# Mixers take h without rstd: VectorE multiplies rstd into each product, means and spread inside the first tile pair

**Profiler page.** One profiled execution on the slowest core, in us unless ns is written; L12 is line 12 of the kernel. 1 busy time (PEld: TensorE's weight loads), 2 busy tenths in 40 slices (PEclk: granted clock), 3 DMA queues, 4 the chain that ended last, 5 costly groups with the idle time before them and its releaser, 6 DMA issues.

```text
span 3505.9 us, 54254 instructions
## 1 busy us (share of the span) xinstructions
PE 3420.9 (98%) x20190; PEld 2965.9 (85%) x20190; DVE 1669.8 (48%) x2649; ACT 1171.2 (33%) x1986; POOL 1348.9 (38%) x530
## 2 busy tenths in 40 slices
PE   7999999989999999999999989999999999999999
PEld 6998999989989898788877768888888878878887
DVE  5476524434765246632446664245433534734242
ACT  2465323324653233222235432122222234322122
POOL 3313444422134444344432224444444434344443
PEclk9999999999999999999999999999999999999999
DMA  3212332322123333232321113333233332233333
GB/s 108 73 44 61 90 96 85 94 64 72 43 63 92 92 90 97 78 102 88 101 79 55 55 55 96 96 92 99 86 100 90 100 93 84 84 90 94 92 96 96
DMA packets 561405, 294.92 MB, mean 84 GB/s; under 512 B 10727, under 2 KB 560230, under 8 KB 561142
## 3 DMA queue, kind: packets, MB, share of 16 engines
q1 hardware_dynamic: 560084, 291.33, 28.3%
q0 software_dynamic: 768, 1.11, 0.1%
q10 hardware_dynamic: 418, 0.62, 0.1%
HBM read 290.93 MB, written 2.10 MB: 84 GB/s over the span
## 4 chain that ended last, share of the span: by engine, by line
PE 61%; issue 29%; POOL 7%; DVE 2%; ACT 1%; POOLq 0%; DMA 0%; SPq 0%; DVEq 0%; ACTq 0%
PE big L2202 51%; POOL wlow L752 7%; PE big L2635 3%; PE big L2243 2%; PE misc L2256 1%; PE misc L2267 0%; PE misc L2689 0%; PE misc L2293 0%; PE misc L2799 0%; PE big L2723 0%; ACT whigh L776 0%; DVE fresh L1492 0%; PE misc L2307 0%; DVE acc L1411 0%; DMA load_xin<-in_x 0%
## 5 line engine op out<-in xcount | busy, mean ns | idle before, releaser
L752 POOL TENSOR_TENSOR wlow<-raw,whigh 128x1024 fp32r<-128x1024 f32 (+1 forms) x508 | 1338.7, 2635 | 2140.1 <-ACT whigh L776 2140.1
L776 ACT CAST whigh<-raw 128x1024 fp32r<-128x1024 f32 (+1 forms) x508 | 563.5, 1109 | 1907.4 <-PE big L2202 1776.9
L2202 PE MATMUL big<-ffn_x2l,whigh 128*128 128x264 f32 (+2 forms) x2016 | 539.1, 322 | 0.0
L2202 PE MATMUL big<-ffn_x2h,whigh 128*128 128x264 f32 (+2 forms) x2016 | 536.8, 320 | 2.1 <-DVE ffn_zg L1594 2.1
L2202 PE MATMUL big<-ffn_x2h,wlow 128*128 128x264 f32 (+2 forms) x2016 | 536.5, 320 | 0.0
L2202 PE MATMUL big<-xhigh,whigh 128*128 128x512 f32 (+1 forms) x1680 | 525.4, 350 | 0.0
L2202 PE MATMUL big<-xlow,whigh 128*128 128x512 f32 (+1 forms) x1680 | 518.2, 346 | 0.0
L2202 PE MATMUL big<-xhigh,wlow 128*128 128x512 f32 (+1 forms) x1680 | 516.0, 344 | 0.0
L2202 PE MATMUL big<-ffn_hidl,whigh 128*128 128x512 f32 (+1 forms) x1232 | 419.8, 364 | 0.0
L2202 PE MATMUL big<-ffn_hidh,wlow 128*128 128x512 f32 (+1 forms) x1232 | 418.7, 363 | 0.0
L2202 PE MATMUL big<-ffn_hidh,whigh 128*128 128x512 f32 (+1 forms) x1232 | 417.6, 362 | 0.0
(11 more groups left out here) (408 smaller groups left out, 4077.3 us busy)
## 6 DMA issues: line engine op xcount, KB each, us to landing
raw<-in_ffn_w_gate_up SPq DMA_DIRECT2D x176, 512.0 KB, 3.8
raw<-in_ffn_w_down SPq DMA_DIRECT2D x96, 704.0 KB, 4.4
raw<-in_ffn_w_up SPq DMA_DIRECT2D x88, 512.0 KB, 3.8
raw<-in_w_in SPq DMA_DIRECT2D x52, 512.0 KB, 3.9
raw<-in_gmlp_w_in SPq DMA_DIRECT2D x32, 512.0 KB, 4.0
raw<-in_attn_w_in SPq DMA_DIRECT2D x24, 512.0 KB, 3.7
raw<-in_w_out SPq DMA_DIRECT2D x16, 512.0 KB, 3.5
raw<-in_gmlp_w_out SPq DMA_DIRECT2D x16, 512.0 KB, 3.6
```

Of the source, the lines that this page charges most:

```text
L752: eng.tensor_tensor(wlow[:, at0:at0 + n], raw[:, at0:at0 + n], whigh[:, at0:at0 + n].bitcast(F32), ALU.subtract).then_inc(slab_split, 1)
L776: eng.copy(whigh[:, at0:at0 + w], raw[:, at0:at0 + w]).then_inc(high_rounded, 1)
L2202: mm = eng.matmul(wide(big, slot, T)[:, c:c + n], w[:, (s * KC + k) * P:(s * KC + k + 1) * P], x[:, (x0 + k) * width + c:(x0 + k) * width ...
```

**Starting point.**

| what | us |
|---|---|
| median of the runs | 3508.4 |
| profiled execution, its span | 3505.9 |
| PE busy in it | 3420.9 (98%) |
| DVE, ACT, POOL busy | 1669.8, 1171.2, 1348.9 |
| first mixer: means start, first matmul of the pair, first matmul after the pair | 31.63, 42.45, 57.16 |
| first mixer: ten matmuls of the means, ten of the spread | 2.29, 2.50 |
| second mixer: means start, first matmul of the pair, first matmul after the pair | 731.75, 741.51, 756.22 |
| all waits of PE on DVE for rcol, two mixers | 4.8 |
| `fresh` (h times gain times rstd) on DVE, 16 times | 0.769 each |
| a product times rstd on DVE, 128x528, in the feed-forward phases | 0.704 each |
| copy of a mixer tile on ACT, 128x528 | 0.59 each |

**Task.**

```python
def rmsnorm(x, g):
    y = xf * lax.rsqrt(jnp.mean(xf * xf, axis=-1, keepdims=True) + EPS)
    return (y * g.astype(jnp.float32)).astype(x.dtype)

def hybrid_mixer(h, w_in, ...):
    proj = jnp.einsum('btd,dc->btc', h, w_in)
    hq, hf, hi, hg, rq, rk, rv, rg, lx, ly = jnp.split(proj, IN_SPLITS, axis=-1)
    ...
    merged = jnp.concatenate([o_hg, o_ret, o_lru], axis=-1)
    return jnp.einsum('btc,cd->btd', merged, w_out)

for l in range(DEPTH):
    h = h + hybrid_mixer(rmsnorm(h, norm_mix_g[l]), w_in[l], ...)
    h = h + conv_glu_ffn(rmsnorm(h, norm_ffn_g[l]), ...)
```

**Patch.** The two mixers get the same kind of operand as the other phases. ScalarE writes `xhigh` as `h` times gain and VectorE the remainder `xlow`, in the second mixer piece by piece as the residual of the phase before is formed, in the first one behind the loading of `h`. The norm's means and spread move into the first pair. Each of the 24 input tiles now leaves PSUM by a VectorE product with `rstd` (`scale(i)`), and ScalarE's sigmoids, silus and the start of the convolution read the tile from SBUF afterwards. The small parameters of the first mixer are computed in four parts between the first four `scale` calls. One buffer of the output stage moves from `rstd` to `lr`, as `rstd` now stays in use.

```diff
-        rtmp, rsqr, htok = acc, sqr, (acc, rstd)
+        rtmp, rsqr, htok = acc, sqr, (acc, lr)
...
+            if ph[0] == "mix":
+                gain_of[n], x_of[n] = ("norm_mix_g", ph[1]), (xhigh, xlow)
...
             high_of(0)
-            high_of(1)
+            eng.wait_ge(par_ready, NROW_TILES)
+            for k in range(KD):
+                if k == KD // 2:
+                    high_of(1)
+                eng.activation(c1(xhigh, k), hc(k), ACT.Identity, scale=gain(0, k)).then_inc(xhigh_ready, 1)
...
-                def begin(i):
+                def ahead(i):
                     high_of(s0 + i + 2)
-                    eng.wait_ge(slab_done, s0 + i + 1)
...
-                    if TILE_HF <= i < TILE_HQ:
-                        f = i - TILE_HF
-                        eng.activation(c1(logf, f), src, ACT.Sigmoid)
-                        leave(eng.activation(c1(kk, f), src, ACT.Sigmoid, scale=-1.0), i)
...
+                def forget_sigmoids(i):
+
+                    tile_wait(TILE_HF + i)
+                    eng.activation(c1(logf, i), c1(kk, i), ACT.Sigmoid)
+                    eng.activation(c1(kk, i), c1(kk, i), ACT.Sigmoid, scale=-1.0).then_inc(hf_ready.sem, 1)
...
-                for k in range(KD):
-                    split_fresh(n, q0 + k, c1(xhigh, k))
...
             eng.wait_ge(par_ready, NROW_TILES)
+            for k in range(KD):
+                low_of(0, k, T1)
...
+                def scale(i):
+
+                    eng.wait_ge(slab_done, s0 + i + 1)
...
+                    eng.tensor_tensor(dst, wide(big, i % 2, T1), rstd[:, 0:T1], ALU.mult).then_inc(tile_out[i % 2], 1)
...
+                for i in range(4):
+                    if n == 0:
+                        small_parameters(i)
+                    scale(i)
...
-                first_pair(first, t0, T1, q0)
+                first_pair(first, t0, T1, q0, n=n)
...
-                    if n not in x_of:
-                        norm_means(n)
-                        norm_spread(n)
```

More of the change, by code:

```diff
@@ L495, in build @@
             fills += KD
-            unfresh[n] = (KD * sum(p[0] in ("cffn", "ffn") for p in plan[:n]) + 4 * sum(p[0] == "mix" for p in plan[:n])
+            unfresh[n] = (KD * sum(p[0] in ("cffn", "ffn") for p in plan[:n])
+                          + (KD + 4) * sum(p[0] == "mix" for p in plan[:n])
                           + KD * sum(p[0] in ("attn", "gmlp") for p in plan[:n + 1]))
@@ L551, in build @@
         logf_ready = Signal(sem("logf_ready"), [(l,) for l in L2])
+        hf_ready = Signal(sem("hf_ready"), [(l, i) for l in L2 for i in range(HH)])
+        hq_ready = Signal(sem("hq_ready"), [(l, i) for l in L2 for i in range(HH)])
         decay_ready = Signal(sem("decay_ready"), [x for x in steps if x[2] >= 2])
@@ L904, in mix, with tile_wait, query_silu, conv_start @@
                 s0, t0, q0 = first.base, tile_of[n], fill_of[n]
-                def begin(i):
+                def ahead(i):
                     high_of(s0 + i + 2)
-                    eng.wait_ge(slab_done, s0 + i + 1)
[L910 to L915, removed]
-                    if TILE_HF <= i < TILE_HQ:
-                        f = i - TILE_HF
-                        eng.activation(c1(logf, f), src, ACT.Sigmoid)
-                        leave(eng.activation(c1(kk, f), src, ACT.Sigmoid, scale=-1.0), i)
[L920 to L929, removed]
+                def tile_wait(i):
+                    eng.wait_ge(tile_out[i % 2], (t0 + i) // 2 + 1)
+                def forget_sigmoids(i):
+                    tile_wait(TILE_HF + i)
+                    eng.activation(c1(logf, i), c1(kk, i), ACT.Sigmoid)
+                    eng.activation(c1(kk, i), c1(kk, i), ACT.Sigmoid, scale=-1.0).then_inc(hf_ready.sem, 1)
+                def query_silu(i):
+                    tile_wait(TILE_HQ + i)
+                    eng.activation(c1(q, i), c1(q, i), ACT.Silu).then_inc(hq_ready.sem, 1)
+                def conv_start(p):
+                    tile_wait(TILE_LX + p)
+                    eng.activation(c1(cv, p), lx[:, p * XP + TAPS - 1:(p + 1) * XP], ACT.Identity,
+                                   bias=pcol("lru_conv_b", l, p), scale=pcol("lru_conv_w", l, 2 * (TAPS - 1) + p)
+                                   ).then_inc(cv_start.sem, 1)
                 def exps(u, part):
@@ L1033, in ret_copy @@
                              misc[:, at0:at0 + 2 * P].rearrange("p (i t) -> p i t", i=2)[:, :, 0:w]).then_inc(ro_ready.sem, 1)
-                def tile_wait(i):
-                    eng.wait_ge(tile_out[i % 2], (t0 + i) // 2 + 1)
-                for k in range(KD):
-                    split_fresh(n, q0 + k, c1(xhigh, k))
                 for i in range(6):
@@ L1044, in mix @@
                         eng.copy(rvtok[:, 256:1280], misc[:, 256:1280]).then_inc(rvtok_ready.sem, 1)
-                    tile(i)
+                        conv_start(0)
+                    ahead(i)
                     if n == 0 and i < len(SMALL_EXPS):
@@ L1049, in mix @@
                         eng.activation(sm(dst, cols), sm(src, cols), ACT.Exp).then_inc(small_act, 1)
[L1051 to L1055, removed]
+                conv_start(1)
                 eng.wait_ge(rkturned.sem, rkturned.at(l))
@@ L1058, in mix @@
                 eng.copy(rktok[:, P:5 * P], misc[:, 1280 + P:1280 + 5 * P]).then_inc(rktok_ready.sem, 1)
-                tile(6)
+                ahead(6)
+                forget_sigmoids(0)
                 gate_sigmoid(0)
-                tile(7)
+                ahead(7)
+                forget_sigmoids(1)
                 gate_sigmoid(1)
-                tile(8)
-                tile(9)
+                ahead(8)
+                forget_sigmoids(2)
+                ahead(9)
+                forget_sigmoids(3)
                 for p in range(2):
@@ L1070, in mix @@
                 for i in range(10, 14):
-                    tile(i)
+                    ahead(i)
+                    if i > 10:
+                        query_silu(i - 11)
                     ret_copy(i - 9)
+                query_silu(3)
                 for p in range(2):
@@ L1079, in mix @@
                 ins.then_inc(logf_ready.sem, 1)
-                tile(14)
+                ahead(14)
                 for p in range(2):
@@ L1083, in mix @@
                     eng.activation(c1(rsqr, p), c1(ro, p), ACT.Square).then_inc(rsq.sem, 1)
-                tile(15)
                 exps(0, 0)
                 exps(0, 1)
-                tile(16)
+                ahead(15)
+                ahead(16)
                 exps(1, 0)
-                tile(17)
+                ahead(17)
                 tokens(0)
@@ L1099, in mix @@
                         exps(u + 2, 0)
-                    if u == 2:
-                        eng.wait_ge(lru_step.sem, lru_step.at(l, 1, 5))
                     if u < LAST - 1:
-                        tile(18 + u)
+                        ahead(18 + u)
                     else:
                         eng.wait_ge(slab_done, s0 + MIX_TILES)
-                        leave(eng.copy(c1(hg_gate, HH - 1), wide(big, 1, T1)), MIX_TILES - 1)
                         for j in range(4):
@@ L1109, in mix @@
                         high_of(s0 + MIX_TILES + 1)
+                    if u == 1:
+                        eng.wait_ge(lru_step.sem, lru_step.at(l, 1, 5))
                     out_copy(u)
@@ L1323, in _ @@
                     continue
-                T = norm_T[norm_of[n]]
-                for k in range(KD if n not in x_of else 0):
-                    split_fresh(n, fill_of[n] + k, c1(xhigh, k, T))
                 {"cffn": ffn, "ffn": ffn, "attn": attn, "gmlp": gmlp}[ph[0]](n, ph)
@@ L1338, in link, with small_parameters @@
                 eng.wait_ge(small_step, step[0])
-            def small_parameters():
+            def small_parameters(part):
                 lg = [par[:, COL[("hg_lb_logits", l, 0)]:COL[("hg_lb_logits", l, 0)] + 4] for l in L2]
@@ L1343, in small_parameters @@
                 mx = sm(S_TMP + 8, 4)
[L1345 to L1358, removed]
                 lam = small[:, S_TMP + 16:S_TMP + 20]
@@ L1364, in small_parameters @@
                 z2 = sm(S_TMP + 4, 4)
[L1365 to L1393, removed]
-                assert step[0] == SMALL_AT[2], step[0]
-                eng.wait_ge(small_act, 3)
@@ L1396, in small_parameters @@
-                fg, f1 = (par[:, COL[key]:COL[key] + KD] for key in (("final_norm_g", None, 0), ("ffn1_norm_2", 0, 0)))
-                link(eng.tensor_tensor(sm(S_FG, KD), fg, f1, ALU.mult))
-                link(eng.tensor_tensor(sm(S_NLAM), sm(S_TMP + 13), sm(S_TMP + 12), ALU.subtract))
-                link(eng.tensor_scalar(sm(S_NLAM), sm(S_NLAM), LAM_INIT, None, ALU.subtract))
+                if part == 0:
+                    link(eng.tensor_tensor(mx, lg[0], lg[1], ALU.max))
+                    link(eng.tensor_tensor(sm(S_TMP, 4), lg[0], mx, ALU.subtract))
```

(110 more changed lines are left out.)

**Outcome.** Run time went down by 0.7%.

The changed kernel takes 3487.72 us (median of 4 runs, 3486.22 to 3491.21); the kernel before, run beside it, 3510.14 us (4 runs, 3507.66 to 3513.74). The ratio is 0.993, its 95% interval 0.9918 to 0.9941, a gain of 21 to 29 us with 22.4 between the medians. Between the two profiled executions (3507.66 and 3486.56 us) the span falls by 21.2 us.

The account below looks back on a forecast made before the run. The prediction took TensorE to bound the kernel, busy for 3420.9 of 3505.9 us. It summed 13.8 (second start) + 7.5 (first start) - 3 (mixers) = 18.3 us saved, giving 3490 us, range 3483 to 3501.

Parts of the forecast that it names:

- Second start: Start of the second mixer: residual's end to past the first pair takes 15 us, not 28.8, saving about 13.8 us.
- 0.8 us wait for the second slab's low part: In the second mixer's first pair: TensorE starts at once and waits only some 0.8 us for this low part.
- means and spread inside: In the second mixer's first pair: the norm's means and spread, at full clock, take an estimated 2.2 us.
- First start: Start of the first mixer: the first pair ends at about 49.5 instead of 57.16, saving about 7.5 us.
- 9 and 2.2 us: First mixer's first pair, after the wait: 12 of 16 steps take 9 us, means and spread 2.2 us.
- The mixers: Inside both mixers: VectorE's products among the scores delay TensorE, a loss of 1.5 us a mixer, 3 in all.
- The other side: In the mixers: late PSUM slots make TensorE wait half a microsecond or more at each of 48 tiles, 3517 us; slower 0.03.

**Why the prediction was right, and where its terms were off.**

The prediction was a gain of 18.3 us to 3490 us; the kernel took 3487.7 us, 22.4 less than the 3510.1 of the kernel before beside it.

**The main cause** is the one forecast: at the start of both mixers TensorE no longer stands still for the norm, nor works at 1.2 GHz behind that wait. Between the last matmul ahead of the second mixer and the tile after its first pair lay 28.77 us (PE busy 18.91, granted clock 0.76) and now lie 15.05 us (busy 14.18, clock 1.00). The first mixer's tile after the pair starts at 50.29 us instead of 57.16. Together that is 20.6 to 20.8 us, against 21.2 between the two traces in all. That the place of the norm carries most of it was shown by putting means and spread back ahead of the pair with everything else left as changed: the kernel took 3502.2 us, 14.5 of the gain gone, and the first mixer's tile after the pair started at 57.24 again; in the second mixer alone, 3495.5 us, 7.8 gone. The operand without rstd gives the rest, 4.4 us of the second start and nothing of the first: what VectorE and ScalarE passed to each other in eight pieces, through a buffer of two, is now written as the residual is formed, so that the pair need not start 3.1 us behind the spread. It is also what makes the other step possible, as matmuls can't start ahead of rstd if their operand holds it.

- *Second start, forecast 13.8 us:* 13.7 to 13.9 measured. The forecast 0.8 us wait for the second slab's low part was 0.88; means and spread inside, forecast at 2.2 us, delayed the pair's matmuls by about 2.1.
- *First start, forecast 7.5 us:* 6.9 measured, but the path was not the forecast one. The forecast waited for the low parts of the two slabs, at 33.0 and 37.8. The pair started at 34.07, as the first low part of the operand came last (VectorE's `xlow`), and its fifth step at 38.92: the second slab was ready at 38.20, but the operand's fifth low part, held up by GpSimd's subtraction of that slab, at 38.77. From there the forecast's 9 and 2.2 us give 50.1, and 50.29 was measured; from its own 37.8 they give 49.0, where it said about 49.5.
- *The mixers, forecast a loss of 3 us:* mis-sized; the traces show 0.6 us each to the end of the output products. The forecast also counted 24 products a mixer, six of them among the scores, and there are 26 and eight. It named the 24 copies that ScalarE loses but put no value on them, and they were too many: ScalarE's busy time fell by 16.5 us in all, where 48 copies of 0.59 would be 28, as its sigmoids and silus now read the tile from SBUF. When every product was made twice the kernel took 3499.2 us, and its trace was 9.8 us late by the second mixer's end; with only the 16 among the scores made twice 3495.0 us, 4.1 late. So VectorE's time is dear there, and the small loss is not because it had room. With 17.4 us of small copies added to ScalarE, about what the change took from it, the kernel took 3491.9 us, 2.9 us late by the same point: it seems that the relief of ScalarE pays part of VectorE's products, though that time overlaps the changed kernel's (3490.95 to 3496.5 against 3486.2 to 3491.2). Why the whole change costs only 1.1 us in the mixers, where the price of the added products (0.19 us each, 9.8 us for 52) less that relief (2.9 us) would say more, stays open; the second of two products need not cost what the first does.
- *The other side,* PSUM slots that come free late at each tile, did not come: after the change the trace names one wait of PE for a product in both mixers, 0.15 us.
- *Not in the forecast:* attention, which the diff doesn't touch, gives 1.5 us between the two traces (the changed one is 19.7 us ahead going in and 21.2 coming out). Its output's root is one small instruction after another on VectorE, and in the trace before one of them met GpSimd's subtraction and took 2.19 us instead of 0.17; PE waited 4.55 us behind it. The changed kernel has 10.2 us at 1.2 GHz there against 3.4, which takes most of that wait's worth back. The change moved the two apart by its shift in time and not by its design, so this part is luck. The forecast's 18.3 and the 21.2 of the traces differ by this 1.5 and by 1.9 less lost in the mixers, with 0.6 the other way at the first start. So the cause and its two large terms were right, and the total is closer than its small terms were.

**What to carry to other kernels.**

Where a factor for each column stands between a reduction and a product, apply it as the product leaves PSUM and put the reduction's own matmuls inside the product: TensorE gets back the waits of the chain and the slow clock after them, here 13.7 us at a start that had stood idle for 9.9. Count what moves off an engine as well as what moves on to it, by the stage in which it lies. And when a change shifts everything after it in time, look in the untouched phases for small instructions that meet or no longer meet another engine's long ones before giving the whole difference to the change, and read what they gave where the stretch is over: here it looked like 3.9 us for a while and was 1.5.

**What the runs showed that was not expected.**

A VectorE instruction on 128x4 numbers takes 0.17 us or 2.19 us. The timeline of the kernel before, in attention (start us, length us):

```profile
2041.31 2.34 POOL L752 TENSOR_TENSOR wlow<-raw,whigh 128x1024 fp32r<-128x1024 f32 x1 [6.30 <-ACT whigh L776]
2041.48 2.19 DVE L1427 TENSOR_SCALAR rcol<-rcol 128x4 int32<-128x4 int32 x1
...
2045.70 0.80 PE L2652 MATMUL big<-att_oh,whigh 128*128 128x512 f32 x1 [4.55 <-DVE h L1517]
```

The same instructions of the kernel after:

```profile
2021.77 0.17 DVE L1434 TENSOR_SCALAR rcol<-rcol 128x4 int32<-128x4 int32 x1
...
2023.82 2.39 POOL L758 TENSOR_TENSOR wlow<-raw,whigh 128x1024 fp32r<-128x1024 f32 x1 [8.53 <-ACT whigh L782]
```

Before, the instruction starts 0.17 us after GpSimd's and ends with it (2043.67 and 2043.65); after, the chain is over when GpSimd starts. With all products doubled, and with those among the scores doubled, the meeting is there again (2.21 and 2.20 us, PE waits of 4.55 and 4.54 us); in the other three runs it is not (0.17 us). What it costs can be read from the whole of attention: against the changed kernel the three traces with the meeting lose 1.4 to 1.5 us there, and the three others lose nothing or gain 0.4. So two of the comparisons above hold about 1.5 us that belong to no product.

The pattern holds in all seven traces. The root's integer instruction occurs 40 times in each, on a few numbers a partition; the 18 that started while GpSimd subtracted took up to 2.41 us and ended 0.03 us after it, and the 262 others took 0.16 to 0.18 us.

The Trainium skill, in "SBUF — State Buffer", section "Who interferes with whom", says that VectorE and GpSimd share a pair of ports as an exclusive lock and that the one which starts second is blocked until the first is done. It says so of VectorE's 2-port modes, which it lets a `tensor_scalar` enter; which mode this one ran in no trace shows, but the rows agree: 2.19 us of a 0.17 us instruction, to GpSimd's end. It also names VectorE instructions with two SBUF inputs against a GpSimd instruction that reads SBUF, and the low parts of the operand in the first mixer (`xlow` from `h` and `xhigh`) took 4.67 us for four while GpSimd subtracted (2.63 of it the first) and 3.20 us for the four before them, which met it only at their start.

The same meeting stands in the wait of 0.15 us for the first product in the changed kernel: the first of the small parameters there (128x4 numbers, from 48.01) took 1.00 us and ended with GpSimd's (49.01 and 48.99), where it took 0.16 us in the run with the norm ahead of both pairs.

```profile
46.61 2.38 POOL L758 TENSOR_TENSOR wlow<-raw,whigh 128x1024 fp32r<-128x1024 f32 x1 [8.40 <-ACT whigh L782]
```

The kernel before also ran at 3506.9 to 3517.0 us over all its runs, a wider band than any of the others. Its profiled execution, 3507.66 us, is near the low end and already holds the meeting in attention, so the meeting alone does not explain the band; what does stays open.
